# Page loads of a paged attention cache split over two DMA queues, with the weight blocks issued in another order

## The chip, the cores and the metric

The kernel runs on one core of one Trainium2 chip. The metric is the time of one execution on the device in microseconds (us), lower is better; of several executions the median counts. The core has five engines that run their own instruction streams and wait for each other through semaphores: TensorE (PE in the profile; its weight loads are PEld), VectorE (DVE), ScalarE (ACT), GpSimd (POOL) and SyncE (SP). SP computes nothing here; it issues DMA transfers. ScalarE and GpSimd can issue transfers too, between their other instructions.

## The reference, cut to what matters

One step of a one-layer hybrid decoder for a prompt of 512 tokens and, with the same weights, for 8 decode sequences of 4 new tokens each. The part that the change touches is the latent attention of the decode sequences over a paged cache of 2048 past tokens, 16 pages of 128 tokens per sequence, whose places in a pool of 160 pages stand in `page_table`:

```python
ckv_past = cache_ckv[page_table].reshape(bs, past, KV_LORA)        # KV_LORA = 256
krope_past = cache_krope[page_table].reshape(bs, past, ROPE_DIM)
s_past = einsum('bqhc,bkc->bhqk', q_lat, ckv_past) + einsum('bqhr,bkr->bhqk', q_rope, krope_past)
p = softmax(concat([s_past, s_new], -1) * scale)
o_lat = einsum('bhqk,bkc->bqhc', p[..., :P], ckv_past) + einsum('bhqk,bkc->bqhc', p[..., P:], ckv_new)
```

Around it stand the input projection, a Mamba-2 branch, attention of the prompt, cross-attention to a memory, the merge of the branches and a feed-forward network.

## The kernel before, in words

All 544 tokens (512 of the prompt and 8 x 4 new ones) are the moving columns of the projections, in two halves of 272. Weights come as a stream of 217 blocks of 128 x 1024 float32 (512 KB), in the order of use, through a ring of four slots in SBUF. SP's queue is written out by hand: `load(n)` issues the next n blocks, each after a wait on `blocks_begun`. TensorE raises that semaphore with the first matmul of each block, and block i may be loaded when block i - 3 has begun, that is, when the block that held its slot is done. On TensorE `next_block()` waits for the landing of the next block (`weights_in_slot0` to `3`), and `project(p, x)` multiplies it with all tokens (32 matmuls of 272 columns, L1515).

The decode sequences are handled one after another (`for b in range(DEC_BATCH)` on every engine). The cached pages are loaded twice, in two layouts:

- `keys`, by GpSimd (L454 to L459): 16 loads of 160 KB for a sequence, each behind a `value_load` that reads the page's number out of the table in SBUF. GpSimd may refill a slot when TensorE has used it (`keys_used`, raised in the scores, L1843).
- `rows`, by SP (`cached_rows`, L553 to L560): 16 loads of 128 KB for a sequence, into four slots `rows[kq]` of four pages each, each load behind a `value_load` (L558) and issued at L560. There is one set of slots for all sequences. SP refills slot kq when `rows_used` shows that TensorE has used it for the sequence before. TensorE raises it with the last matmul of each slot in `cached_values` (L1875).

For sequence b TensorE does, in this order: the scores over `keys` (L1839, L1843); `project(0)` with a block of the memory query's weights; the turned weights of the softmax, for which it waits on ScalarE's exponential (L866, L868); the first half of `project(1)` with a block of gate weights; `cached_values(b)`, 32 matmuls over `rows` (L1875); the second half of `project(1)`; and a third block with 32 matmuls of 128 columns (L1891). So each sequence uses three blocks. ScalarE's part for a sequence is the exponential, the evictions of `project(0)` (L871), of the turned weights (L874), a small exponential (L877) and the eviction of `project(1)`, the gates (L879). Before the first sequence come the eight heads of the prompt's attention, whose buffers `rows` shares. SP therefore waits for `head_out` of the last head before its first page load, and ScalarE evicts that product at L859.

Of the kernel before, what the change touches and what calls it, by code (L numbers as in the profile page):

```python
# [4 lines left out]
D_MODEL, SEQ, DEC_BATCH, DEC_SEQ = 1024, 512, 8, 4  # L5
PAGE, N_PAGES, N_POOL = 128, 16, 160
MLA_HEADS, Q_LORA, KV_LORA, NOPE, ROPE, V_DIM = 8, 384, 256, 128, 64, 128
# [111 lines left out]
def v2(ap):  # L119

    return ap.rearrange("p (a n) -> p a n", a=2)
# [7 lines left out]
def blocks_before(name):  # L129
    n = 0  # L130
    for part, trips, per in PHASES:
        if part == name:
            return n
        n += trips * per
# [3 lines left out]
def loaded_before(block, slot):  # L138
    return len(range(slot, block, RING))

CREDIT = {"acc0_free": 1, "acc1_free": 1, "blocks_begun": 8, "keys_used": 4,
          "rows_used": 4, "split_begun": 1}
# [27 lines left out]
def program(nc, stream, x_t, mem_t, const, vec, conv_state, ssm_state, pages, ckv_rows, page_cols,  # L170
# [7 lines left out]
    with ExitStack() as ctx:  # L178
        def sb(name, cols, dt=F, rows=P):
            return ctx.enter_context(nc.sbuf_tensor(name, [rows, cols], dt))  # L180
# [8 lines left out]
        page_ids = sb("page_ids", DEC_BATCH * N_PAGES, I32, 1)  # L189
# [39 lines left out]
        sem = {name: ctx.enter_context(nc.semaphore(name)) for name in SEMAPHORES}  # L229
# [122 lines left out]
        rows = [k(4 * KV_LORA) for _ in range(4)]  # L352
# [144 lines left out]
        @block.sync  # L497
        def _(sp):

            block_at = Count(None)  # L500

            def load(n=1):
                for _ in range(n):
                    at = block_at.value()
                    s = at % RING
                    if at >= SPLIT_FROM + RING:
                        sp.wait_ge(sem["split_ready"], at - RING - SPLIT_FROM + 1)
                    elif at == SPLIT_FROM + RING - 1:
                        sp.wait_ge(sem["split_begun"], CREDIT["split_begun"] + 1)
                    elif at >= RING:  # L510
                        sp.wait_ge(sem["blocks_begun"], CREDIT["blocks_begun"] + at - RING + 2)
                    sp.dma_start(ring[:, s * BLOCK:(s + 1) * BLOCK],
                            stream[at]).then_inc(sem[f"weights_in_slot{s}"], 16)
                    block_at.next()

            def load_cum(pair):
                g, hp = pair // GC, pair % GC
                if pair >= 2:
                    sp.wait_ge(sem["y_ready"], pair - 1)
                for j in range(2):  # L520
                    h = g * HG + 2 * hp + j
                    sp.dma_start(cum_r[2 * (pair % 2) + j], cum_d[h:h + 1, 0:SEQ].broadcast_to([P,
                            SEQ])).then_inc(sem[f"cum{pair % 2}_loaded"], 16)

            def load_cum_s(g):
                if g:
                    sp.wait_ge(sem["y_s_ready"], g)
                sp.dma_start(dec_new, cum_d[g * HG:(g + 1) * HG, SEQ:T].rearrange("(o h) t -> o h t",
                        o=1).broadcast_to([NS, HG, NS])).then_inc(sem["rows_s_loaded"], 16)

            load()
            sp.dma_start(cst[:, :], const).then_inc(sem["const_loaded"], 16)
            load(QC - 1)
            sp.wait_ge(sem["dt_ready"], 1)
            sp.dma_start(cum_d, dtw["cum"]).then_inc(sem["cum_stored"], 16)
            load()
            sp.wait_ge(sem["cum_stored"], 16)
            for g in range(GROUPS):
                load()
                load_cum(g * GC), load_cum_s(g)  # L540
                load()
                load_cum(g * GC + 1)
                load(6)
                load_cum(g * GC + 2)
                load()
                load_cum(g * GC + 3)
                load()

            load(blocks_before("sample") - blocks_before("mem_k"))

            def cached_rows(b):
                if b == 0:
                    sp.wait_ge(sem["head_out"], MLA_HEADS)  # L553
                for kq in range(4):
                    if b:
                        sp.wait_ge(sem["rows_used"], CREDIT["rows_used"] + 4 * (b - 1) + kq + 1)
                    for g in range(4):
                        page = sp.value_load(page_ids[0:1, b * N_PAGES + kq * 4 + g:b * N_PAGES + kq * 4 + g + 1],  # L558
                                             min_val=0, max_val=N_POOL - 1)
                        sp.dma_start(rows[kq][:, g * KV_LORA:(g + 1) * KV_LORA],  # L560
                                     ckv_rows[page]).then_inc(sem[f"rows_in_slot{kq}"], 16)

            sp.wait_ge(sem["page_ids_loaded"], 16)
            cached_rows(0)
            load(5)
            for b in range(1, DEC_BATCH):
                cached_rows(b)
                load(3 if b < DEC_BATCH - 1 else 1)

            def cached_mem(n):  # L570
                i = n % 4
                if n < 2:
                    sp.wait_ge(sem["keys_used"], CREDIT["keys_used"] + 4 * DEC_BATCH)
                elif n < 4:
                    sp.wait_ge(sem["rows_used"], CREDIT["rows_used"] + 4 * DEC_BATCH)
                else:
                    sp.wait_ge(sem["mem_used"], n - 3)
                dst, src = (slot_k[i], memk_cols[n]) if n < DEC_BATCH else (slot_v[i], memv_rows[n - DEC_BATCH])
                sp.dma_start(dst, src).then_inc(sem[f"mem_in_slot{i}"], 16)

            load(2)
            for n in range(4):
                cached_mem(n)
            load(3)
            cached_mem(4), cached_mem(5)
            load()
            cached_mem(6), cached_mem(7)
            load(2)
            cached_mem(8), cached_mem(9)
            load()  # L590
            cached_mem(10), cached_mem(11)
            load(2)
            cached_mem(12), cached_mem(13)
            load()
            cached_mem(14), cached_mem(15)
            load(sum(n * b for _, n, b in PHASES) - blocks_before("merge_m") - 2)

        @block.scalar
        def _(act):
# [229 lines left out]
            def read_kv():  # L829
                act.wait_ge(sem["k_ready"], t.next("k_ready"))  # L830
                act.activation(k_n, bank[0][:, :], ACT.Copy).then_inc(sem["kv_read"], 1)
                act.wait_ge(sem["v_ready"], t.next("v_ready"))
                act.activation(v_tm, bank[1][:, :].rearrange("p (b v) -> p b v", v=P),
                        ACT.Copy).then_inc(sem["kv_read"], 1)
# [10 lines left out]
            for h in range(MLA_HEADS):  # L845
# [14 lines left out]
                if h < MLA_HEADS - 1:  # L860
                    read_kv()

            act.wait_ge(sem["stored"], t.next("stored", 48))
            for b in range(DEC_BATCH):
                act.wait_ge(sem["max_ready"], t.next("max_ready"))
                act.activation(s_prob, bank[0][:, :], ACT.Exp, scale=A_SCALE, bias=s_stat[:, 2:3],  # L866
                        accum_out=s_stat[:, 3:4])
                act.activation(p_new, s_new, ACT.Exp, scale=A_SCALE, bias=s_stat[0:NS, 2:3],  # L868
                        accum_out=s_stat[0:NS, 4:5]).then_inc(sem["exp_ready"], 1)
                act.wait_ge(sem["acc0_ready"], t.next("acc0_ready"))  # L870
                act.activation(v2(q_mem[:, b, :]), accv(0), ACT.Copy).then_inc(sem["acc0_free"], 1)  # L871
                t.skip("acc0_free")
                act.wait_ge(sem["prob_turned"], t.next("prob_turned"))
                act.activation(s_prob_t, bank[2][:, :].rearrange("p (g n) -> p g n", n=P),  # L874
                        ACT.Copy).then_inc(sem["turned_out"], 1)
                act.wait_ge(sem["s_diff_ready"], t.next("s_diff_ready"))
                act.activation(s_w, s_diff, ACT.Exp, scale=A_SCALE).then_inc(sem["s_w_ready"], 1)  # L877
                act.wait_ge(sem["acc1_ready"], t.next("acc1_ready"))
                act.activation(v2(gates[:, b, :]), accv(1), ACT.Tanh, scale=0.5,  # L879
                        bias=bias_of(0, b)).then_inc(sem["acc1_free"], 1)  # L880
                t.skip("acc1_free")
                t.skip("acc0_ready"), t.skip("acc0_free")
            act.wait_ge(sem["act_over"], 1)
            act.activation(act_mark[0:1, 1:2], act_mark[0:1, 0:1], ACT.Copy).then_inc(sem["gate_a_ready"], 1)
            act.wait_ge(sem["mem_v_read"], DEC_BATCH)
# [1251 lines left out]
```

## Time and profile before

| | us |
|---|---|
| median of 3 runs | 1874.85 |
| lowest and highest | 1868.94, 1878.43 |
| the profiled execution | 1868.94 |
| its span, first to last instruction | 1867.3 |
| TensorE busy in it | 1748.2 (94%) |
| mean granted clock of TensorE | 0.972 of full speed |
| the eight decode sequences | about 883 to 1107 |

The profiled execution is one of the three runs. Its times are counted from the span's start. "SPq" is SP's own queue of instructions; a row such as "17.27 SPq L560 DMA_DIRECT2D x16" is the stretch in which SP issues 16 transfers, not the time that they take. An arrow in square brackets names what ended the idle time in front of a row. PEclk is the granted clock of TensorE, 1.00 for 2.4 GHz and 0.50 for 1.2 GHz.

### The profile page before, as it was taken

What the parts mean: (1) busy time and instruction counts of PE and PEld (TensorE: products, weight loads), DVE (VectorE), ACT (ScalarE), POOL (GpSimd) and SP (SyncE); (2) the same over time, 40 slices, a digit from 0 to 9 for tenths busy, and PEclk for the clock granted to TensorE, in tenths of its full rate; (3) what the DMA queues carried; (4) which work ended last, traced back from release to release, by engine and by line L of the source; (5) the groups of instructions that cost most, each with busy time, mean ns of one, the idle gap of its engine ahead of it and who ended that gap; (6) DMA issues with size and microseconds to landing.
All of it is one profiled execution on the core that took longest, in us unless ns stands there. A gap on an engine that the chain in (4) does not pass through costs nothing.

```text
span 1867.3 us, 25269 instructions
## 1 busy us (share of the span) xinstructions
PE 1748.2 (94%) x10220; PEld 1444.8 (77%) x10220; DVE 680.8 (36%) x1228; ACT 374.9 (20%) x737; POOL 360.9 (19%) x314
## 2 busy tenths in 40 slices
PE   7999989989999999999799999999994999999995
PEld 5766767767787878877577777778884999999994
DVE  4655757557341122111121222311214861077103
ACT  1151332513312111111111110100114111111112
POOL 0030131311311000000233300100123434334330
PEclk9998989989999999999899999999996999999998
DMA  4422314223244212221678765422310222232211
GB/s 165 156 74 84 137 58 147 85 80 120 96 138 148 79 57 74 63 68 52 192 243 257 240 237 197 164 68 68 91 57 31 83 83 88 91 91 82 78 57 48
DMA packets 70406, 206.59 MB, mean 111 GB/s; under 512 B 10161, under 2 KB 26674, under 8 KB 65682
## 3 DMA queue, kind: packets, MB, share of 16 engines
q1 hardware_dynamic: 57872, 157.11, 26.4%
q10 hardware_dynamic: 6274, 26.88, 3.6%
q0 software_dynamic: 6144, 20.98, 3.6%
q8 instruction: 81, 1.33, 0.3%
q14 instruction: 35, 0.29, 0.0%
HBM read 190.08 MB, written 14.86 MB: 110 GB/s over the span
## 4 chain that ended last, share of the span: by engine, by line
PE 88%; DVE 5%; DMA 2%; ACT 2%; issue 2%; SPq 1%; ACTq 0%; POOL 0%; POOLq 0%; DVEq 0%
PE acc L1515 35%; PE acc L1562 23%; PE acc L1788 6%; PE acc L1754 2%; PE bank L1698 2%; PE acc L1736 1%; PE acc L1891 1%; DVE work L1041 1%; PE bank L1543 1%; PE bank L1803 1%; PE bank L1822 1%; PE bank L1804 1%; PE bank L1534 1%; PE bank L1905 1%; PE bank L1773 1%
## 5 line engine op out<-in xcount | busy, mean ns | idle before, releaser
L1515 PE MATMUL acc<-xt,ring 128*128 128x272 f32 x2496 | 607.6, 402 | 11.4 <-DMA ring<-in_stream 11.4
L1515 PEld LDWEIGHTS acc<-xt,ring 128*128 128x128 f32 x2496 | 476.9, 194 | 135.9 <-issue 39.5
L1562 PE MATMUL acc<-x_parts,f_parts 128*128 128x272 f32 x1664 | 233.4, 291 | 24.4 <-POOL f_parts L481 24.4
L481 POOL TENSOR_TENSOR f_parts<-ring,f_parts 128x1024 fp32r<-128x1024 f32 x72 | 174.3, 2421 | 403.7 <-ACT f_parts L638 403.6
L1562 PEld LDWEIGHTS acc<-x_parts,f_parts 128*128 128x128 f32 x1664 | 220.5, 191 | 25.1 <-issue 24.8
L1562 PE MATMUL acc<-f_parts 128*128 128x272 f32 x1536 | 197.3, 290 | 6.2 <-DVE mark L1480 6.2
L1562 PEld LDWEIGHTS acc<-f_parts 128*128 128x128 f32 x1536 | 195.5, 190 | 7.1 <-DVE mark L1480 6.7
L459 POOL DMA_DIRECT2D work<-in_page_cols x128 | 68.8, 538 | 482.0 <-PE bank L1843 372.8
L638 ACT ACTIVATE f_parts<-ring 128x1024 fp32r<-128x1024 f32 x72 | 76.5, 1062 | 372.2 <-PE acc L1562 366.3
L1788 PE MATMUL acc<-branch,ring 128*128 128x272 f32 x512 | 120.0, 392 | 0.0
L1788 PEld LDWEIGHTS acc<-branch,ring 128*128 128x128 f32 x512 | 96.0, 190 | 18.8
L1490 DVE TENSOR_TENSOR xt<-xt,acc 128x544 f32<-128x544 f32 x16 | 11.5, 722 | 186.6 <-PE acc L1562 186.6
L1476 DVE TENSOR_SCALAR f_parts<-attended 128x544 fp32r<-128x544 f32 x32 | 76.2, 2381 | 1.1
L1041 DVE SCALAR_TENSOR_TENSOR work<-work,vecs 128x600 f32<-128x600 f32 x72 | 70.3, 976 | 2.5
L429 POOL TENSOR_TENSOR work<-work 128x384 f32<-128x384 f32 x32 | 37.3, 1165 | 128.5 <-ACT work L730 128.5
L1515 PE MATMUL acc<-attended,ring 128*128 128x272 f32 x256 | 60.4, 394 | 0.5 <-DVE attended L1400 0.5
L1515 PE MATMUL acc<-branch,ring 128*128 128x272 f32 x256 | 60.1, 393 | 0.6 <-DVE branch L1437 0.6
L1515 PEld LDWEIGHTS acc<-attended,ring 128*128 128x128 f32 x256 | 48.2, 190 | 11.4 <-issue 1.2
L1515 PEld LDWEIGHTS acc<-branch,ring 128*128 128x128 f32 x256 | 48.6, 190 | 10.8 <-DVE branch L1437 0.8
L1698 PE MATMUL bank<-work 32*128 32x512 f32 x64 | 37.0, 702 | 20.1 <-DVE attended L1182 13.8
L1562 PE MATMUL acc<-mg_parts,f_parts 128*128 128x272 f32 x256 | 52.5, 300 | 2.3 <-DVE x_parts L1452 2.3
L839 ACT ACTIVATE work<-acc,vecs 128x544 f32<-128x544 f32 x16 | 11.5, 716 | 196.7 <-PE acc L1515 196.7
(304 smaller groups left out, 1815.5 us busy)
## 6 DMA issues: line engine op xcount, KB each, us to landing
ring<-in_stream SPq DMA_DIRECT2D x217, 512.0 KB, 3.6
work<-in_page_cols POOLq DMA_DIRECT2D x128, 160.0 KB, 3.7
work<-in_ckv_rows SPq DMA_DIRECT2D x128, 128.0 KB, 2.6
attended<-in_ssm_state ACTq DMA_DIRECT2D x8, 1024.0 KB, 7.6
work<-cum_rows SPq DMA_DIRECT2D x32, 256.0 KB, 4.5
out_ssm_s<-attended ACTq DMA_DIRECT2D x8, 1024.0 KB, 6.4
work<-in_memk_cols SPq DMA_DIRECT2D x8, 1024.0 KB, 6.5
work<-in_memv_rows SPq DMA_DIRECT2D x8, 1024.0 KB, 6.4
```

What stands on the lines that cost most here:

```text
L429: pool.tensor_tensor(r, r, C_[:, P:SEQ], MUL).then_inc(sem["c_scaled"], 1)
L459: pool.dma_start(keys[kq][:, i * KEYS_W:(i + 1) * KEYS_W], page_cols[p]).then_inc(sem[f"keys_in_slot{kq}"], 16)
L481: pool.tensor_tensor(split[j][1], ring[:, s * BLOCK:(s + 1) * BLOCK], split[j][0].bitcast(F), SUB).then_inc(sem["split_ready"], 1)
L638: act.activation(split[j][0], ring[:, s * BLOCK:(s + 1) * BLOCK], ACT.Copy).then_inc(sem["hi_ready"], 1)
L1041: dve.scalar_tensor_tensor(out=c, in0=ext[j][:, i:i + CL], scalar=tap(i), in1=c, op0=MUL, op1=ADD).then_inc(sem[signal], 1)
L1476: dve.tensor_scalar(hi, q, 1.0, None, MUL).then_inc(sem["dve_step"], 1)
L1515: m = pe.matmul(acc[p][:, half, 0:width], w[:, k * P:(k + 1) * P], x(kk)[:, half * width:(half + 1) * width], start=kk == 0, stop=kk == n_ ...
L1534: m = pe.matmul(bank[half][:, 0:HT], C("ones"), X[:, c, half * HT:(half + 1) * HT], start=c == 0, stop=c == KC - 1)
L1562: m = pe.matmul(acc[p][:, half, 0:HT], w[:, k * P:(k + 1) * P], x[:, kk, of], start=kk == 0 and n == 0, stop=kk == n_blocks * KC - 1 and n ...
L1698: m = pe.matmul(bank[2 + i % 2][:, :], b_mask[:, i, :], xw[0:NS, NB, :], start=True, stop=True)
L1754: m = pe.matmul(acc[p][:, half, 0:HT], w[:, c * 256 + off:c * 256 + off + P], cq[:, c, half * HT:(half + 1) * HT], start=c == 0, stop=c == 2)
L1788: m = pe.matmul(acc[1][:, half, 0:HT], w[:, k * P:(k + 1) * P], BR[:, kk, half * HT:(half + 1) * HT], start=kk == 0, stop=kk == 2 * KC - 1)
```

## The change

`cached_rows` on SP issues only the pages of slots 0 and 1, eight per sequence, after one wait for slot 1 instead of one per slot. The pages of slots 2 and 3 are issued by ScalarE: for sequence 0 after the last head of the prompt's attention, for sequence b + 1 after ScalarE's part of sequence b. The weight blocks stand elsewhere in SP's order: before, it was the pages of sequence 0, five blocks, then for each of the sequences 1 to 7 its pages and three blocks (one after the last), then two. After, it is the pages of sequence 0, then for each of the sequences 1 to 7 three blocks and its pages, then three, then two. The number of transfers and their bytes are the same.

```diff
@@ on SP @@
             def cached_rows(b):
-                if b == 0:
+                if b:
+                    sp.wait_ge(sem["rows_used"], CREDIT["rows_used"] + 4 * b - 2)
+                else:
                     sp.wait_ge(sem["head_out"], MLA_HEADS)
-                for kq in range(4):
-                    if b:
-                        sp.wait_ge(sem["rows_used"], CREDIT["rows_used"] + 4 * (b - 1) + kq + 1)
+                for kq in range(2):
                     for g in range(4):
                         page = sp.value_load(page_ids[...], min_val=0, max_val=N_POOL - 1)
                         sp.dma_start(rows[kq][:, g * KV_LORA:(g + 1) * KV_LORA],
                                      ckv_rows[page]).then_inc(sem[f"rows_in_slot{kq}"], 16)

             sp.wait_ge(sem["page_ids_loaded"], 16)
             cached_rows(0)
-            load(5)
             for b in range(1, DEC_BATCH):
+                load(3)
                 cached_rows(b)
-                load(3 if b < DEC_BATCH - 1 else 1)
+            load(3)
@@ on ScalarE @@
+            def cached_rows(b):
+                if b:
+                    act.wait_ge(sem["rows_used"], CREDIT["rows_used"] + 4 * b)
+                for kq in range(2, 4):
+                    for g in range(4):
+                        page = act.value_load(page_ids[...], min_val=0, max_val=N_POOL - 1)
+                        act.dma_start(rows[kq][:, g * KV_LORA:(g + 1) * KV_LORA],
+                                      ckv_rows[page]).then_inc(sem[f"rows_in_slot{kq}"], 16)
+
+            cached_rows(0)
             act.wait_ge(sem["stored"], t.next("stored", 48))
             for b in range(DEC_BATCH):
                 ...
                         bias=bias_of(0, b)).then_inc(sem["acc1_free"], 1)
                 t.skip("acc1_free")
                 t.skip("acc0_ready"), t.skip("acc0_free")
+                if b < DEC_BATCH - 1:
+                    cached_rows(b + 1)
```

## Rows read from the trace of the kernel before

**Rows 1.** The page's first part: busy us, share of the span, instructions.
```profile
PE 1748.2 (94%) x10220; PEld 1444.8 (77%) x10220; DVE 680.8 (36%) x1228; ACT 374.9 (20%) x737; POOL 360.9 (19%) x314
```

**Rows 2.** TensorE's longest wait in the stage: us in total, times, longest.
```profile
PE acc L1515 <- DMA ring<-in_stream: 11.4, 1, 11.4
```

**Rows 3.** Timeline, TensorE, 881 to 976: start us, us, what [idle before].
```profile
885.67 0.23 PE L1849 MATMUL bank<-work 128*32 128x32 f32 x2
897.34 9.61 PE L1515 MATMUL acc<-xt,ring 128*128 128x272 f32 x32 [11.45 <-DMA ring<-in_stream]
...
925.31 7.60 PE L1515 MATMUL acc<-xt,ring 128*128 128x272 f32 x32
```

**Rows 4.** Timeline of SP's queue, 850 to 1128: start us, us, transfers issued.
```profile
874.81 17.27 SPq L560 DMA_DIRECT2D work<-in_ckv_rows  x16
...
914.85 17.20 SPq L560 DMA_DIRECT2D work<-in_ckv_rows  x16
932.10 2.96 SPq L512 DMA_DIRECT2D ring<-in_stream  x3
...
1070.61 17.74 SPq L560 DMA_DIRECT2D work<-in_ckv_rows  x16
```

**Rows 5.** Chain of waits, 870 to 910: start us, us, what.
```profile
892.12 5.08 DMA ring<-in_stream
```

**Rows 6.** Ring blocks, L512: all 217, then those issued at 932.1 and 1088.4.
```profile
DMA to landing us min/median/max: 3.3/3.6/11.7
...
L512 SPq DMA_DIRECT2D ring<-in_stream x1: 428/428/428, 932.1 to 932.1; - x1
...
DMA to landing us min/median/max: 6.6/6.6/6.6
...
L512 SPq DMA_DIRECT2D ring<-in_stream x1: 431/431/431, 1088.4 to 1088.4; - x1
...
DMA to landing us min/median/max: 3.7/3.7/3.7
```

**Rows 7.** Timeline: key loads of GpSimd, TensorE's first scores of sequence 7.
```profile
886.37 0.54 POOL L459 DMA_DIRECT2D work<-in_page_cols  x1 [311.65 <-PE bank L1843]
...
887.51 0.54 POOL L459 DMA_DIRECT2D work<-in_page_cols  x1 [0.61 <-issue]
...
925.85 0.54 POOL L459 DMA_DIRECT2D work<-in_page_cols  x1 [21.65 <-PE bank L1843]
...
1079.79 1.08 PE L1839 MATMUL bank<-work 128*32 128x256 f32 x16 [1.55 <-DMA work<-in_page_cols]
```

**Rows 8.** Busy by stretch while SP alone issues pages: last PEclk, DMA share, GB/s.
```profile
914.80:923.40 8.60, 8.60 (x72) 7.57 (x75) 1.22 (x5) 0.71 (x1) 0.00 (x0) 1.00 0.35 107
```

**Rows 9.** Gaps of TensorE (timeline), and stretches behind them (columns as in rows 8).
```profile
137.38 0.66 PE L1698 MATMUL bank<-work 32*128 32x512 f32 x1 [2.10 <-DVE branch L1206]
...
267.37 3.77 PE L1698 MATMUL bank<-work 32*128 32x512 f32 x4 [4.22 <-DVE attended L1182]
...
1839.53 0.50 PE L1543 MATMUL bank<-work,cst 128*128 128x272 f32 x1 [2.59 <-ACT work L618]
...
137.00:143.00 6.00, 5.62 (x20) 3.62 (x20) 4.04 (x7) 1.29 (x2) 1.64 (x1) 1.00 0.01 3
...
1840.00:1846.00 6.00, 6.00 (x21) 4.70 (x20) 3.86 (x6) 4.18 (x7) 0.00 (x0) 0.72 0.00 0
...
267.00:279.00 12.00, 11.63 (x23) 6.67 (x24) 3.76 (x7) 0.00 (x0) 0.00 (x0) 0.59 0.28 91
```

**Rows 10.** Timeline of ScalarE, 885 to 928: start us, us, what [idle before].
```profile
887.59 0.69 ACT L866 ACTIVATE work<-bank,work 128x512 f32<-128x512 f32 x1 [13.20 <-DVE work L1348]
...
918.58 0.71 ACT L879 ACTIVATE branch<-acc,vecs 128x544 f32<-128x544 f32 x1 [9.24 <-PE acc L1515]
927.02 0.69 ACT L866 ACTIVATE work<-bank,work 128x512 f32<-128x512 f32 x1 [7.73 <-DVE work L1348]
...
927.91 0.18 ACT L868 ACTIVATION_READ_ACCUMULATOR work<-work 32x1 f32 x1
```

More of the change, by code:

```diff
@@ L861, in _ @@
                     read_kv()
+            def cached_rows(b):
[3 more added lines that the diff above has]
+                    for g in range(4):
+                        page = act.value_load(page_ids[0:1, b * N_PAGES + kq * 4 + g:b * N_PAGES + kq * 4 + g + 1],
+                                              min_val=0, max_val=N_POOL - 1)
+                        act.dma_start(rows[kq][:, g * KV_LORA:(g + 1) * KV_LORA],
+                                      ckv_rows[page]).then_inc(sem[f"rows_in_slot{kq}"], 16)
+            cached_rows(0)
             act.wait_ge(sem["stored"], t.next("stored", 48))
```

## The prediction

> **What bounds the kernel now.** I read the head of the page first: TensorE is busy 1748.2 us, 94% of the 1867.3 us span [rows 1], so the change matters only where it opens or closes a gap on TensorE. TensorE's list of waits has one gap inside the stage the diff touches that is worth much: 11.4 us in front of L1515, released by the landing of a `ring` block [rows 2]. The timeline places it: TensorE ends the scores of the first decode sequence at 885.90 (885.67 + 0.23) and starts `project(0)` at 897.34, 11.45 us later [rows 3]. SP's own timeline says why: its queue spends 874.81 to 892.08 issuing the 16 page loads of sequence 0 (17.27 us, 1.08 us each), and only then issues ring blocks [rows 4]. In the chain of waits the first block takes 5.08 us from there [rows 5]. So here it is the time of issuing that is short, not bandwidth.
>
> From then on there is no such gap. One sequence lasts 25.96 us (the page loads of the next two start at 914.85 and 940.82 [rows 4]), TensorE runs without a stop into `project(0)` of sequence 1 at 925.31 [rows 3], since before the change its block was issued ahead of the 16 pages: `load(5)` comes before `cached_rows(1)`, and the three blocks of 932.10 [rows 4] are sample blocks 5, 6, 7, needed later.
>
> I count sample blocks from 0: sequence b uses 3b (`project(0)`), 3b+1 (`project(1)`) and 3b+2. I call t the first page issue of an SP group (914.85 for sequence 1's pages, in the middle of block 1). TensorE starts block 3b at t + 10.46 (925.31 - 914.85).
>
> **SP, eight pages fewer.** Each group takes 8 x 1.079 = 8.63 us instead of 17.27. The three waits on `rows_used` that go cost nothing now: the group of sequence 0, which has none of them, takes 17.27 us, the group of sequence 1, which has all, 17.25 to the next issue (932.10 - 914.85) [rows 4].
>
> For sequence 0 the first ring block is issued at 874.81 + 8.63 = 883.44. Its landing is the disputed duration L, below; with L = 4.4 it lands at 887.84, TensorE starts 0.14 later (in the rows: landing at 892.12 + 5.08 = 897.20, start 897.34), and the gap shrinks from 11.45 to 2.08. After the long gap the 32 matmuls took 9.61 us against 7.60 for the same 32 at 925.31 [rows 3]: 2.01 us more, which go as well.
>
> **SP, the order of blocks.** This is the part that costs. `load(5)` becomes `load(3)`, so block 3 now stands behind `cached_rows(1)`, block 6 behind `cached_rows(2)`, and so on to block 21 behind `cached_rows(7)`: seven times the block that TensorE needs next waits until SP has seen `rows_used` and issued eight pages. It is issued at t + 8.63, lands at t + 8.63 + L, and TensorE wants it at t + 10.46. The gap is 8.63 + L + 0.14 - 10.46 = L - 1.69. A sequence whose start is late moves its own t with it, so the gap comes again each time and is not caught up. Blocks 3b+1 and 3b+2 follow 0.43 us apart and are wanted some 7.6 us and more later: hidden.
>
> L is between these rows [rows 6]: of all 217 blocks none landed in under 3.3 us. The block at 1088.4, issued right behind 16 pages after the last key loads, took 3.7; the one at 892.12 took 5.08 [rows 5] and the one at 932.1 took 6.6, both behind 16 pages and with key loads under way for 6 us (since 886.37 and 925.85 [rows 7]). In the new order key loads start only when the scores end, as at 925.85, t + 11.0, when the block has been under way for 2.4 us; but ScalarE's pages now run beside it. A single stream of pages keeps the DMA engines at 0.35 share [rows 8], so two leave room. I take the middle of 3.7 and 5.08, L = 4.4, and keep 3.7 and 6.6 as ends. Gap each time: 2.71 us (2.01 to 4.91).
>
> A rule speaks to this. The Trainium skill ("DMA: Bandwidth & Descriptors", Queues, rings and completion order) says that every DMA engine takes turns between the queues that have work. By that rule the block shares its engines with ScalarE's pages although they are off SP's queue; by the quiet row the sum below would be near zero, by full sharing it is that of the second rival.
>
> **The clock.** A gap also costs what follows it [rows 9]. After nine gaps of 2.1 to 3.1 us in this trace (first and last shown) the granted clock fell to half, 1.2 GHz, six times, for a loss of 6 x (1 - 0.72) = 1.68 us each; the first, at 137.38, kept 2.4 GHz. After the three gaps of 4.2 us it fell every time and for longer: 12 x (1 - 0.59) = 4.9 us for the one shown, 4.2 to 4.9 for the three. For a gap of 2.7 us I take 6/9 x 1.68 = 1.12 us; ends 0 and 4.6.
>
> **ScalarE, eight pages more.** The trace has no page load on ScalarE; SP's cost 1.08 us, and GpSimd's key loads, which read the same table, 1.14 (887.51 - 886.37) [rows 7]. ScalarE ends the gate eviction at 919.29 (t + 4.4) and has nothing until the exponential at 927.02 [rows 10]. Eight pages end at 928.0 to 928.6, so the exponential is 1 to 1.6 us late. With its partner it takes 1.1 us (to 927.91 + 0.18), and TensorE wants it at the end of `project(0)`, 932.9 (925.31 + 7.60 [rows 3]); the cover holds up to (932.9 - 1.1 - 919.29) / 8 = 1.56 us a page, more once TensorE itself is late. Above that each extra 0.1 us a page would cost 0.8 us a sequence. I take nothing. ScalarE's wait on `rows_used` is over when it gets there, as it has just evicted a product that ends after the cached values. For sequence 0 its pages start with SP's, at 874.8, and end by 884; the exponential is due at 887.59: hidden. The pages of ScalarE start earlier than SP's second eight did and are needed a sequence later: hidden.
>
> **Keys.** Sequence 7 now waits 1.55 us for its last key loads [rows 7]. These are issued from the end of the scores before, and each sequence gets 3.8 us longer, so this gap goes: 1.55 us gained.
>
> **The sum.** Seven times (2.71 + 1.12) = +26.8. First gap: 11.45 + 2.01 - 2.08 - 1.12 = -10.3. Keys -1.55. Together +15.0 us. The profiled execution took 1868.94 us (its span of 1867.3 and 1.6 around it), so it would become 1883.9; it is the fastest of three whose median is 1874.85, and what is compared are medians: 1874.85 + 15.0 = 1890.
>
> **Rivals.**
> *Hidden anyway.* The block meets quiet DMA engines, L = 3.7, and gaps of 2.0 us leave the clock alone: 7 x 2.01 = 14.1; first gap 1.39 (883.44 + 3.7 + 0.14 - 885.90), a gain of 12.1; keys 1.55. Net +0.4, 1875. With the clock falling as above it would be +9. For it: 3.7 us was measured behind 16 pages. Against it: there no second stream ran.
> *Contention and a long fall of the clock.* L = 5.1 to 6.6 and gaps of 3.4 to 4.9 us. At 5.1 with the lesser fall: 7 x (3.41 + 1.12) = 31.7, first gap -9.6, keys -1.55, +20.6. At 6.6 with 4.6 us of fall: 7 x 9.5 = 66.6, first gap 11.45 + 2.01 - 4.28 - 4.6 = 4.6 gained, +60. Between them, gaps of 3.4 us with long falls: +45, 1920. For it: three queues meet, and gaps of 4.2 us fell three times of three. Against: keys start late.
> *Faster: the ring block is on time.* This needs SP's eight pages to be out sooner. The point at which it decides is a gap of 0.7 us or less each time: 7 x 0.7 = 4.9 against 14 to 15 gained, -9.4. At L = 4.4 the issue would have to come at t + 6.6, 0.83 us a page, and with no gap at all -13.5 to -15, 1860. For it: only 0.34 us of the 1.08 is the DMA instruction. Against: the groups in the trace take 1.08, the last 17.74 / 16 = 1.11 [rows 4].
> *ScalarE's pages are dear.* At 2.5 us each they end at 939.3 and the exponential at 940.4, 7.5 us after TensorE wants it; the 3.8 us of the other losses cover half, 7 x 3.7 = +26 more, 1916. For it: no row shows its price. Against: SP and GpSimd agree within 6%.
>
> **Chances.** A gap of 2 to 3.5 us with occasional falls (forecast, +5 to +28): 0.57. Hidden anyway: 0.18. Long falls or dear pages: 0.18. Faster: 0.07. 0.5%, 9.4 us, is about what a measurement of this kernel can tell from no change. The low part of the forecast's case lies within it, so: faster 0.06, the same 0.26, slower 0.68. The range is 1873 (hidden anyway, less a little for the medians) to 1920 (long falls). The likeliest case's own range is 1880 to 1903.
>
> **What would show it.** Right: SP groups of eight pages in 8.6 us; the first gap down to about 2 us; seven new gaps of 2 to 3.5 us in front of L1515, released by `ring<-in_stream`, 29 to 30 us apart; some of them followed by a half clock; no wait for keys at sequence 7. Wrong: no gap before blocks 3, 6, ... 21, or gaps of over 4 us with the clock at half through each `project(0)`, or TensorE waiting for ScalarE's exponential.

## The result, and the profile after

The change made the kernel slower: 1902.95 us median of 4 runs (1896.15 to 1908.82) against 1873.72 us median of 4 runs of the kernel before (1868.94 to 1878.43). The ratio is 1.0154, 95% interval 1.011 to 1.020, that is +29 us. The prediction was 1890 with a range of 1873 to 1920 and a chance of 0.68 for slower.

The profiled execution took 1905.42 us, with a span of 1903.8. Lines from 862 on have other numbers than before: `project` is L1528 (it was L1515), the first scores L1852 (L1839), `cached_values` L1888 (L1875), ScalarE's exponential L877 (L866), its page loads L870.

TensorE's waits in the stage (us in total, times, longest) show what to look for, against the one wait of 11.4 in [rows 2]:

```profile
PE acc L1528 <- DMA ring<-in_stream: 28.8, 8, 5.3
```

The timeline of TensorE, all eight starts of `project(0)`, against [rows 3]:

```profile
896.62 9.26 PE L1528 MATMUL acc<-xt,ring 128*128 128x272 f32 x32 [2.48 <-DMA ring<-in_stream]
...
927.88 9.14 PE L1528 MATMUL acc<-xt,ring 128*128 128x272 f32 x32 [3.57 <-DMA ring<-in_stream]
...
959.84 10.22 PE L1528 MATMUL acc<-xt,ring 128*128 128x272 f32 x32 [4.38 <-DMA ring<-in_stream]
...
991.23 9.03 PE L1528 MATMUL acc<-xt,ring 128*128 128x272 f32 x31 [2.75 <-DMA ring<-in_stream]
...
1021.70 7.57 PE L1528 MATMUL acc<-xt,ring 128*128 128x272 f32 x32 [2.77 <-DMA ring<-in_stream]
...
1052.97 9.73 PE L1528 MATMUL acc<-xt,ring 128*128 128x272 f32 x32 [5.27 <-DMA ring<-in_stream]
...
1085.83 10.36 PE L1528 MATMUL acc<-xt,ring 128*128 128x272 f32 x32 [4.70 <-DMA ring<-in_stream]
...
1117.50 9.26 PE L1528 MATMUL acc<-xt,ring 128*128 128x272 f32 x32 [2.88 <-DMA ring<-in_stream]
```

The first gap shrank from 11.45 us to 2.48. Seven new ones stand before sequences 1 to 7, 26.32 us in all. Read the second column too. A row `x32` is one `project(0)`; in the row of 991.23 one record is missing, and with it the length is 9.26 us (`991.23 9.26` in the chain of waits). The same work takes 7.57 us behind the gap of 2.77 and 9.1 to 10.4 behind the six others. That is the clock. Two stretches of ten microseconds behind the starts (columns as in [rows 8]; the third number from the end is the granted clock) show a start with a fall and the one without:

```profile
959.00:969.00 10.00, 9.16 (x29) 7.21 (x30) 0.15 (x1) 0.00 (x0) 4.42 (x9) 0.69 0.76 263
...
1021.00:1031.00 10.00, 9.30 (x45) 7.47 (x46) 0.84 (x5) 2.05 (x6) 4.47 (x10) 1.00 0.80 274
```

The queues of SP and ScalarE, first two sequences (start, length of the stretch in which the transfers are issued), against [rows 4]:

```profile
882.97 7.81 ACTq L870 DMA_DIRECT2D work<-in_ckv_rows  x8
883.06 8.06 SPq L560 DMA_DIRECT2D work<-in_ckv_rows  x8
891.16 1.38 SPq L512 DMA_DIRECT2D ring<-in_stream  x3
...
913.82 8.43 SPq L560 DMA_DIRECT2D work<-in_ckv_rows  x8
...
922.30 1.40 SPq L512 DMA_DIRECT2D ring<-in_stream  x3
```

The late block is issued 8.48 us after the first page (922.30 - 913.82), as forecast. ScalarE needs 0.98 us a page. And the chain of waits has the landing of each of the eight blocks (start, us from issue to landing), against [rows 5] and [rows 6]:

```profile
891.16 5.33 DMA ring<-in_stream
...
922.30 5.45 DMA ring<-in_stream
...
953.05 6.65 DMA ring<-in_stream
...
986.45 4.65 DMA ring<-in_stream
...
1016.54 5.02 DMA ring<-in_stream
...
1045.91 6.93 DMA ring<-in_stream
...
1079.10 6.60 DMA ring<-in_stream
...
1112.70 4.67 DMA ring<-in_stream
```

For sequences 1 to 7 the mean is 5.71 us.

To compare profiles I measure the stage from ScalarE's eviction of the last head (873.79 before, 882.04 after) to the first values of the memory attention (L1905 at 1106.88 before, L1918 at 1143.38 after): 233.09 us before, 261.34 after, +28.25. The 8.25 us by which the stage begins later are not put down to the change: nothing that stands ahead of it was touched, and in the profiles of the experiments it begins anywhere from 874.2 to 879.0. Over the first 600 us the granted clock is 0.97 in the profile before and 0.95 in the one after; why is not known. So the profiled executions differ by 36.5 us and the medians by 29.2, and the stage is what the profiles are compared by.

The 28.25 us add up:

| part | us |
|---|---|
| seven gaps | +26.32 |
| slow matmuls behind them (second column of the timeline, 9.26 for the row of 991.23, less 7.57 each) | +12.55 |
| first gap, 11.45 to 2.48 | -8.97 |
| slow matmuls behind it, 9.61 - 7.60 before, 9.26 - 7.57 after | -0.32 |
| wait for keys at sequence 7 [rows 7], gone | -1.55 |
| sum | +28.0 |

### The profile page after: what moved, and what is told of

It reads as the page before. It is cut to its first block, busy times and chain, and to the rows that moved or that the text cites. A ratio compares the mean times of both kernels' runs of the same rounds, so it can differ in the third digit from the quotient of the medians.

```text
span 1903.8 us, 25271 instructions
## 1 busy us (share of the span) xinstructions
PE 1768.7 (93%) x10220; PEld 1458.4 (77%) x10220; DVE 677.9 (36%) x1228; ACT 374.9 (20%) x737; POOL 360.9 (19%) x314
## 4 chain that ended last, share of the span: by engine, by line
PE 84%; DVE 5%; DMA 4%; SPq 3%; ACT 2%; issue 2%; ACTq 0%; POOL 0%; DVEq 0%; POOLq 0%
PE acc L1528 35%; PE acc L1575 23%; PE acc L1801 6%; PE acc L1767 2%; DMA ring<-in_stream 2%; PE bank L1711 2%; SPq L558 1%; PE acc L1749 1%; SPq L560 1%; DVE work L1054 1%; PE bank L1556 1%; PE bank L1816 1%; PE bank L1835 1%; PE bank L1817 1%; PE bank L1888 1%
## 5 line engine op out<-in xcount | busy, mean ns | idle before, releaser
L1528 PE MATMUL acc<-xt,ring 128*128 128x272 f32 x2496 | 622.9, 409 | 28.8 <-DMA ring<-in_stream 28.8
L1528 PEld LDWEIGHTS acc<-xt,ring 128*128 128x128 f32 x2496 | 487.4, 198 | 158.8 <-issue 57.5
L1503 DVE TENSOR_TENSOR xt<-xt,acc 128x544 f32<-128x544 f32 x16 | 11.5, 722 | 186.5 <-PE acc L1575 186.5
L1528 PE MATMUL acc<-attended,ring 128*128 128x272 f32 x256 | 60.4, 394 | 0.5 <-DVE attended L1413 0.5
L1528 PE MATMUL acc<-branch,ring 128*128 128x272 f32 x256 | 60.1, 393 | 0.6 <-DVE branch L1450 0.6
L1528 PEld LDWEIGHTS acc<-attended,ring 128*128 128x128 f32 x256 | 48.2, 190 | 11.4 <-issue 1.2
L1528 PEld LDWEIGHTS acc<-branch,ring 128*128 128x128 f32 x256 | 48.6, 190 | 10.8 <-DVE branch L1450 0.8
L839 ACT ACTIVATE work<-acc,vecs 128x544 f32<-128x544 f32 x16 | 11.4, 716 | 196.7 <-PE acc L1528 196.7
```

Of the source, the lines that this page charges most:

```text
L1528: m = pe.matmul(acc[p][:, half, 0:width], w[:, k * P:(k + 1) * P], x(kk)[:, half * width:(half + 1) * width], start=kk == 0, stop=kk == n_ ...
```

## The experiments

Each is compared with runs of the kernel before on the same chip. "Stage" is the stretch defined above in the profile of the experiment, less the 233.09 us of before. It is one execution, the ratio is of medians of several, so the two differ by some us (up to 7 below).

| kernel | median us | before | ratio, 95% interval | stage |
|---|---|---|---|---|
| the change | 1902.95 | 1873.72 | 1.0154 (1.011 to 1.020) | +28.3 |
| order alone | 1976.89 | 1873.37 | 1.0554 (1.052 to 1.0588) | +107.7 |
| split alone | 1864.05 | 1873.37 | 0.9954 (0.9935 to 0.9973) | -9.7 |
| change, one block moved | 1864.34 | 1874.86 | 0.9949 (0.9933 to 0.9966) | -8.9 |
| change, no pages by ScalarE | 1876.96 | 1873.37 | 1.0022 (1.0004 to 1.004) | +3.2 |
| change, narrow pages by ScalarE | 1883.43 | 1870.21 | 1.0066 (1.0044 to 1.0089) | +11.6 |
| change, late block alone | 1893.92 | 1873.37 | 1.0109 (1.0081 to 1.0138) | +27.7 |
| change, 16 extra matmuls in the gap | 1915.65 | 1870.21 | 1.0244 (1.0221 to 1.0267) | +43.6 |
| change, 8 extra matmuls in the gap | 1886.83 | 1874.86 | 1.0065 (1.0047 to 1.0084) | +16.8 |
| before, two blocks first | 1860.33 | 1870.21 | 0.9942 (0.9926 to 0.9959) | -13.6 |
| split, two blocks first | 1861.06 | 1870.21 | 0.9953 (0.9934 to 0.9971) | -13.5 |

**Order alone.** The kernel before with the new order of the blocks:

```diff
             cached_rows(0)
-            load(5)
             for b in range(1, DEC_BATCH):
+                load(3)
                 cached_rows(b)
-                load(3 if b < DEC_BATCH - 1 else 1)
+            load(3)
```

> The new order of the weight blocks alone; SP issues all 16 pages of each sequence, as before. Theory (block 3b is late because it stands behind the pages): it is now issued at t + 17.25, so each of the seven gaps before project(0) of sequences 1 to 7 is 17.25 + L + 0.14 - 10.46 = 12 to 13.5 us with L of 5.1 to 6.6, followed by some 2 us of half clock, and the first gap stays at 11.45: about +100 us against the kernel before. Rival (the loss comes from the pages that ScalarE issues, its time or its traffic): no seven gaps, time as before.

TensorE's waits in the stage:

```profile
PE acc L1515 <- DMA ring<-in_stream: 103.0, 8, 14.1
```

The seven gaps are 11.1 to 14.1 us, and the stage is 107.7 us longer: 89.0 from these gaps, 16.8 from slow matmuls behind them. The theory had 12 to 13.5 us and the first gap unchanged; that gap was 14.0, with a landing of 6.99 us. The position of block 3b behind the pages is enough for a loss, without any page on ScalarE.

Two rows of the chain of waits, the third landing and the last, say something of L that comes up again below:

```profile
979.77 7.02 DMA ring<-in_stream
...
1188.60 4.05 DMA ring<-in_stream
```

Here the late block is issued 17 us after the first page, and key loads have been under way for 6 us (the block of 979.77 behind a first key load at 973.81). The landings of sequences 1 to 6 are 5.2 to 7.2 us, mean 6.3, with no page on ScalarE at all. At sequence 7 there are no key loads left, and the landing is 4.05.

**Split alone.** The changed kernel with SP's blocks in the old order (the diff above undone).

> The pages split over SP and ScalarE, the weight blocks in the order of the kernel before (five blocks ahead of the pages of sequence 1). Theory: no gaps at sequences 1 to 7, the first gap 2 to 3 us instead of 11.45, so -9 to -11 us against the kernel before (ratio 0.995), the wait for keys at sequence 7 still there. Rival (ScalarE's pages cost something of themselves): the time of before or more, with waits for ScalarE's exponential or for keys.

All waits of TensorE for transfers in the stage:

```profile
PE acc L1528 <- DMA ring<-in_stream: 3.4, 1, 3.4
...
PE bank L1852 <- DMA work<-in_page_cols: 2.0, 1, 2.0
```

One gap of 3.4 us is left of the 11.45 (2 to 3 were expected; the landing was 6.22 us), none at the sequences 1 to 7, and the wait for keys is still there. Page loads on ScalarE cost nothing of themselves. This part of the change is a gain of 8.6 us at the ratio's middle.

**One block moved.** The changed kernel, block 3b ahead of the pages of sequence b:

```diff
             cached_rows(0)
+            load(4)
             for b in range(1, DEC_BATCH):
-                load(3)
                 cached_rows(b)
-            load(3)
+                load(3 if b < DEC_BATCH - 1 else 2)
```

> The changed kernel with one block moved: load(4) after the pages of sequence 0, then pages and three blocks in turn, so that block 3b is issued ahead of the pages of sequence b instead of behind them. Theory (the position of this one block makes the whole loss): no gaps at sequences 1 to 7, the first gap 2.5 to 3.5 us, -8 to -10 us against the kernel before. Rival (the two blocks behind it, or ScalarE's pages, are late as well): gaps of over 1 us remain at some of the sequences.

Its waits are those of the split alone, 2.8 us for the first block and 1.8 for keys. The other two blocks of a sequence still follow the pages and make no gap. So the whole loss hangs on one block of three, and moving it turns a ratio of 1.0154 into 0.9949.

**No pages by ScalarE.** The changed kernel; ScalarE issues pages for sequence 0 only, and the attention of sequences 1 to 7 uses what lies in slots 2 and 3:

```diff
-                if b < DEC_BATCH - 1:
-                    cached_rows(b + 1)
...
-                    for kq in range(4):
+                    for kq in range(2 if b else 4):
                         pe.wait_ge(sem[f"rows_in_slot{kq}"], t.next(f"rows_in_slot{kq}", 4 * 16))
```

> The changed kernel, but ScalarE issues no pages after those of sequence 0, and TensorE multiplies what lies in slots 2 and 3; the latent attention of sequences 1 to 7 is therefore left out in part. Theory A (ScalarE's page stream next to the block makes its landing 5.7 us on average where a quiet one took 3.7): landings of about 4, gaps of 2 to 2.5 us, some 12 us from the gaps and 5 to 8 us of half clock less than the changed kernel, +8 to +12 us against the kernel before. Theory B (the key loads and the two blocks behind it do): landings and gaps as in the changed kernel, +25 to +30 us.

The chain of waits, from issue to landing; in the first row ScalarE's pages of sequence 0 are there, in the others there are none:

```profile
885.61 5.71 DMA ring<-in_stream
...
917.07 3.69 DMA ring<-in_stream
...
944.51 3.78 DMA ring<-in_stream
...
1001.66 4.05 DMA ring<-in_stream
...
1084.75 3.73 DMA ring<-in_stream
```

The seven landings are 3.69 to 4.05, mean 3.79, in place of 5.71, though the key loads and the two blocks behind are as before. The block of sequence 0 in the same execution, with ScalarE's pages beside it, takes 5.71. This is theory A, and the loss is below the 8 to 12 us that it gave: the gaps fall from 26.32 us to 11.86, the clock falls behind one of the seven instead of six (1.7 us in place of 12.55), and of 28.3 us of loss 3.2 are left. How busy the DMA engines are during a landing (columns as in [rows 8]), first without ScalarE's pages, then in the change:

```profile
944.50:948.40 3.90, 2.39 (x34) 0.87 (x25) 1.74 (x8) 0.00 (x0) 0.54 (x1) 1.00 0.78 257
...
953.05:959.80 6.75, 2.40 (x34) 0.88 (x25) 2.63 (x13) 1.07 (x4) 2.05 (x4) 0.89 0.92 290
```

**Narrow pages by ScalarE.** The same number of transfers and of rows, a quarter of the bytes, from sequence 1 on:

```diff
-                        act.dma_start(rows[kq][:, g * KV_LORA:(g + 1) * KV_LORA],
-                                      ckv_rows[page]).then_inc(sem[f"rows_in_slot{kq}"], 16)
+                        n = 64 if b else KV_LORA
+                        act.dma_start(rows[kq][:, g * KV_LORA:g * KV_LORA + n],
+                                      ckv_rows[page][:, 0:n]).then_inc(sem[f"rows_in_slot{kq}"], 16)
```

> The changed kernel, but of each page that ScalarE issues for sequences 1 to 7 only 64 of the 256 columns are loaded: the same 128 rows a page, a quarter of the bytes; the latent attention of these sequences is left out in part. Theory A (the bytes of ScalarE's pages delay the block): a quarter of the delay of 2 us is left, landings of 4.2 us, +5 to +10 us against the kernel before. Theory B (each row is a packet with a cost of its own, or it is the turns between the queues): landings of 5 to 5.7 us, +18 to +29 us.

The waits for ring blocks, sequence 0 included:

```profile
PE acc L1529 <- DMA ring<-in_stream: 18.0, 8, 3.3
```

The seven gaps are 15.2 us in all, the landings 3.64 to 5.16, mean 4.27. The mean gap is 1.69 us with no pages by ScalarE, 2.17 with a quarter of the bytes, 3.76 with all: 0.48 of 2.07 us of delay, a quarter for a quarter. So the delay goes with the bytes of the second page stream; its number of rows and transfers was the same. The single landings scatter by more than a microsecond, so the quarter is a rough one, and the loss of 11.6 us in the stage (13.2 by the medians) is a little above the 5 to 10 that theory A gave.

**Late block alone.** The changed kernel; SP waits for the landing of the late block before it issues the next two (the same for the three blocks after the last pages):

```diff
-                load(3)
+                load(1)
+                at = block_at.value() - 1
+                sp.wait_ge(sem[f"weights_in_slot{at % RING}"], 16 * (at // RING + 1))
+                load(2)
...
```

> The changed kernel, but SP waits until the late block has landed before it issues the two blocks behind it. Theory A (ScalarE's pages lengthen the landing): landings of 5.5 us on average and gaps as in the changed kernel, +25 to +30 us. Theory B (the late block shares the DMA engines with the two blocks behind it, issued 0.4 us later): landings of 4 to 4.5 us, gaps of 2.5 us, +10 to +18 us against the kernel before.

The landings are 4.36 to 6.17 us, mean 5.40 (5.71 in the change), the gaps 23.2 us in all. The stage is 27.7 us longer, the median 20.5. The landings are theory A's. What the two blocks behind add, 0.3 us of landing, is not clear of the scatter: the first block, from code that is the same, landed in 5.33 to 6.22 us in five profiles with blocks behind it, and in 6.65 here with none. The seven gaps are 3.1 us shorter, but the first gap is 1.3 longer (3.80) and the slow matmuls cost 1.2 more, so the stage of this profile is hardly shorter. The median lies between the two expectations; one profile cannot say why.

**Extra matmuls in the gap.** The changed kernel, with 16 matmuls more, later with 8, whose result `project(0)` overwrites:

```diff
+                pe.wait_ge(sem["acc0_free"], t.value("acc0_free") + 1)
+                for k in range(8):
+                    pe.matmul(acc[0][:, 0, 0:HT], C("ident"), X[:, k % KC, 0:HT], start=True, stop=True)
                 project(0, of_x)
```

> The changed kernel, with 16 extra matmuls of 272 columns on TensorE between the scores of each decode sequence and project(0); their result is overwritten. They take 16 x 0.24 = 3.8 us, so they stand in the gap. Theory (12.9 us of the loss are the half clock behind the seven gaps, 1.7 behind the first): TensorE stays at 2.4 GHz, what is left of the gaps is up to 1.5 us, the eight starts are at the later of the landing and 3.8 us: 8 x 4.2 = 33 us in place of 28.8 + 14.6 = 43.4, so about 10 us less than the changed kernel in spite of 30 us more work, +19 us against the kernel before. Rival (the clock falls cost little): the extra matmuls only add what exceeds the short gaps, +30 us or more.

I had the length of a matmul wrong: a float32 matmul of 272 columns is two in the records (a row `x32` for the 16), so 16 took 7.5 us. The rows `x32` of `project(0)` are 16 matmuls of the kernel too, not 32 as the description of the kernel has it. They fill every gap and the clock never falls in the stage. 8 x 7.45 - 11.45 - 2.01 - 1.55 = 44.6 us was to be expected from that, and 43.6 is what the stage shows, but it doesn't separate the theories. With 8:

> As the version with the filled gap, with 8 extra matmuls in place of 16. There the 16 took 7.5 us and not 3.8 (each is two in the records), so 8 take 3.8 us. Theory (12.9 us of the loss are the half clock behind the seven gaps, 1.7 behind the first): no fall of the clock, project(0) starts at the later of the landing and 3.8 us, 8 x 4.2 = 33 us in place of 43.4: +18 to +20 us against the kernel before, 10 us less than the changed kernel although TensorE does 30 us more work. Rival (the falls cost little, the gaps alone made the loss): as the changed kernel or slower, +28 us or more.

The timeline of TensorE at sequence 2, and the whole stage by stretch, columns as in [rows 8]:

```profile
945.52 3.93 PE L1867 MATMUL acc<-xt,cst 128*128 128x272 f32 x16
949.97 7.57 PE L1528 MATMUL acc<-xt,ring 128*128 128x272 f32 x32 [0.52 <-DMA ring<-in_stream]
...
884.00:1124.00 240.00, 237.40 (x1595) 180.43 (x1584) 44.31 (x180) 25.77 (x65) 62.68 (x116) 1.00 0.66 217
```

The clock stays at 1.00 through the stage, the longest wait for a block is 0.5 us, and the stage is 11.5 us shorter than in the changed kernel (+16.8 in place of +28.3), although TensorE does 30 us more. Its starts are 8 x 3.77 + 1.6 = 31.8 us late in all, against 28.8 in the change. So the slow matmuls of the change cost 11.5 + 31.8 - 28.8 = 14.5 us. That is 12.8 behind the seven gaps and 1.7 behind the first, and it agrees with the 12.55 read off the timeline. By the medians the version is 12.0 us slower than the kernel before, 6 us less than the 18 to 20 expected; the stage, at 16.8, misses by one. Either way it is on the side of the theory and far from the 28 or more of the rival.

**Two blocks first.** What the first gap is worth by itself: the kernel before, all pages on SP, and then the same on top of the split:

```diff
             sp.wait_ge(sem["page_ids_loaded"], 16)
+            load(2)
             cached_rows(0)
-            load(5)
+            load(3)
```

> The kernel before, all 16 pages on SP, with the first two of the five blocks issued ahead of the pages of sequence 0. Theory (the first gap is SP's 17.3 us of issuing in front of the block, whatever the queue of the pages): the first gap of 11.45 us and the 2.0 us of half clock behind it go, nothing else changes: -13 us against the kernel before, ratio 0.993. Rival (the pages of sequence 0 or the third block come too late then): a new wait at the cached values or at the third block of sequence 0.

> The pages split over SP and ScalarE as in the change, the order of the kernel before for the blocks, and the first two of the five blocks ahead of the pages of sequence 0. Theory (with the blocks in time the split is worth nothing): the same as the version with all pages on SP and two blocks first, -13 us against the kernel before. Rival (the split frees SP for something that counts): 2 us or more better than that version; or, if ScalarE's pages hurt elsewhere, worse.

The timeline of the version with all pages on SP (start, us):

```profile
869.41 0.33 SPq L512 DMA_DIRECT2D ring<-in_stream  x1
...
879.41 17.25 SPq L560 DMA_DIRECT2D work<-in_ckv_rows  x16
...
890.33 0.23 PE L1850 MATMUL bank<-work 128*32 128x32 f32 x2
890.49 7.60 PE L1516 MATMUL acc<-xt,ring 128*128 128x272 f32 x32
```

A block is issued 10 us ahead of the pages, and TensorE goes from the scores to `project(0)` without a gap. The stages are 13.6 and 13.5 us shorter than before: the first gap and the clock behind it, 11.45 + 2.01 = 13.46. The ratios are 0.9942 and 0.9953 (-9.9 and -9.2 us in the medians, less than the 13 of the theory), their intervals overlap. Both versions beat both kernels of the case, and with the blocks in time the split is worth nothing that can be measured. By the ratios they are also not told apart from the split alone (0.9954) and the change with one block moved (0.9949); that they gain 4 to 5 us more is seen in the stage of the profiles only.

## Why the prediction was right, and where its sizes were off

- **First gap.** Forecast 2.08 us and a gain of 10.3 with its clock; measured 2.48 and 9.3. Near, and in part by luck: the landing was 5.33 us in place of 4.4, and the block was issued 8.10 us behind the first page in place of 8.63, which took half of that back.
- **The order of the blocks makes seven gaps.** Right in place, number and releaser. The order alone shows that the position is enough, and the version with one block moved shows that it is necessary.
- **The issue of the late block at t + 8.63.** Measured 8.1 to 8.7, mean 8.41. Right.
- **Its landing, L.** This is the term that was mis-sized: 4.4 us taken, 5.71 measured (4.65 to 6.93). With the issue 0.2 us sooner, 1.05 us are missing from the mean gap (3.76 in place of 2.71), 7 x 1.05 = 7.3 us in all. I took the middle between a landing behind pages with no other stream and one with key loads beside it, on the ground that two page streams at 0.35 share each leave room. That ground left out the block itself: without ScalarE's pages the DMA engines were already 0.78 busy during a landing (from 944.50), and 0.92 with them (from 953.05). Without ScalarE's pages the landing is 3.79, the quiet row of [rows 6] to within 0.1 us, so the row was well read for a block that meets key loads only at its end. Key loads lengthen a landing too where they run from its start: 6.3 us in the order alone, without ScalarE's pages, against the one landing of 4.05 where they are absent. In the change they begin 2.5 us after the issue (924.78 against 922.30) and meet a block that ScalarE's pages have held up. At 1112.70, where no key loads follow, the landing was 4.67, and the mean of the six others is 5.88; how the delay divides between the two streams was not measured beyond that one landing.
- **The rule that was weighed against it.** The Trainium skill ("DMA: Bandwidth & Descriptors", Queues, rings and completion order) has each DMA engine take turns between its queues. The trace agrees that another queue's pages delay the block, by 1.9 us here, and by a quarter of that with a quarter of their bytes. The sum should have leaned to its side.
- **The clock.** Forecast 1.12 us behind each gap, 7.8 in all, from a fall behind six of nine gaps; measured 12.55 in the timeline and 12.8 by the matmuls that filled the gaps. Two things were mis-sized. The clock fell behind six of seven gaps, which at the 1.68 us of the forecast is 10.1. And the falls behind the gaps of 4.38, 4.70 and 5.27 us, which lie above the 2.7 for which the term was priced, cost 2.2 to 2.8 us each. The three gaps that stayed at 2.75 to 2.88 cost 1.69, 0 and 1.69, as the rows of before have it. The long fall of 4.2 to 4.9 us that the rival took over from another stage did not come at all: even behind the gaps of 11.1 to 14.1 us of the order alone it was 1.7 to 3.0. The first gap of before said so already, 2.01 us behind 11.45.
- **ScalarE's page loads.** Forecast at nothing. Right: 0.96 to 1.05 us a page, and no wait of TensorE for the exponential.
- **Keys.** Forecast -1.55. Right, and each version without the gaps has this wait again (1.4 to 2.0 us).
- **The sum.** +15.0 forecast, +28.3 in the stage and +29 in the medians. 7.3 of the difference are L, 4.7 the clock behind the seven gaps, 1 the first gap. The mechanism was right and its size was not: the loss is nearly twice the forecast. That 1902.95 still falls in the likeliest case's own range (1880 to 1903) is luck. By its landings the run belongs to the rival of contention and long falls, by its clock it does not. That rival was given 0.18, together with dear pages, and its half about the landing deserved more.

## What to carry to other kernels

When one queue issues both what is needed next and what is needed later, go through its order block by block and set the time of issue plus the landing against the time of use. Half the issues ahead of a block is no gain if the block was ahead of all of them before. Price a landing beside every stream that will run at that time, not beside the one that runs there now. And in this stage a gap on TensorE of over 2 us cost what it cost and then, mostly, 1.5 to 3 us more behind it; the cheapest way out was two lines that put the next blocks first.

## What the runs showed of the hardware

- A second stream of 128 KB pages lengthened the landing of a 512 KB block from 3.79 to 5.71 us. With a quarter of the bytes in the same number of rows it was 4.27. "DMAs initiated by the scalar, sync or gpsimd engine will ultimately run on the same 16 DMA engines and interleave with each other, regardless of the engine that started them." So says the Trainium skill ("DMA: Bandwidth & Descriptors", Issuing engines are not separate DMA queues), and that issuing from several engines saves only the time of issuing. The trace agrees with both: the landing grew by the other queue's pages, and the two versions with the first blocks in time are alike, 0.9942 and 0.9953, with and without the split.
- A landing that began 6 us into GpSimd's key loads took 6.3 us on average, with no page on ScalarE; one without key loads took 4.05.
- A float32 matmul of 272 columns left two records in the trace and took 0.47 us: 16 of them stand as `x32` and took 7.5 us.
- TensorE with 30 us of useless matmuls in its gaps was 11.5 us faster in the stage than with the gaps left empty, since the granted clock stayed at 1.00.
